# Product keys: the first query piece on the unnormed stream, the rest of the queries between picks

## The diff under test

The queries of head 0 are formed from amp * x, split as it leaves the residual, and are multiplied afterwards by 1/rms and given the product of the shift as a bias (two extra columns carry it). The squares are summed on VectorE, so that one product gives the mean. The keys' load waits for `ho` instead of the finished residual. The first two rows of keys are handled per 128 tokens. h and its split are made after the first indices are out, the first four picks are scored outside the second search, and the queries of the other heads and their weight halves are spread over picks 2 to 49.

```diff
-WHOLE_BY_VECTOR = (2, 4, 6)
+RAW_AT, MEAN_AT = 0, 7
+QUERIES_AT = {1: 2, 2: 5, 3: 12, 4: 22, 5: 31, 6: 40, 7: 49}
+HIGHS_AT = {3: 6, 4: 15, 5: 24, 6: 33, 7: 42}
+LOWS_AT = {3: 9, 4: 18, 5: 27, 6: 36, 7: 45}
...
 TensorE, peer():
-                mean_square("f2", E, m["sq"], DC)
-                unread("f2", E, 10, 7)
+                def raw_queries():
...
+                    for c in range(DC):
...
+                        if c == 6:
+                            mean_of_sum("f2", E, bank("ms:f2", MEAN_AT), m["sq"][:, 0, :])
+                        pe.wait_ge(*at(f"raw_high:{c}"))
+                        product(w_high, m["raw_high"], c, T + 2)
+                        pe.wait_ge(*at(f"raw_low:{c}"))
+                        mm = product(w_high, m["raw_low"], c, T)
...
+                        mm = product(w_low, m["raw_high"], c, T + 2)
...
-                queries(0)
-                turned_rows_of_h(0)
+                raw_queries()
                 pe.wait_ge(keys_in, 16)
-                keyed(0, 5)
-                for i in range(1, 4):
+                unread("f2", E, 3, 6)
+                for t in range(TT):
+                    keyed_first(t)
+                unread("h_f2", E, 12, 6)
+                for i in range(4):
                     turned_rows_of_h(i)
-                for i in (1, 2):
-                    queries(i)
-                    keyed(i, 5 + 2 * (i % 2))
                 for g in range(PICKS):
-                    if g in (2, 14, 26, 38, 50):
-                        queries(3 + g // 12)
-                    if g in (4, 16, 28, 40, 52):
-                        keyed(3 + g // 12, 5 + 2 * ((3 + g // 12) % 2))
+                    for i, at_pick in QUERIES_AT.items():
+                        if g == at_pick:
+                            queries(i)
+                        if g == at_pick + (1 if i < 3 else 2):
+                            keyed(i, 5 + 2 * (i % 2))
...
 VectorE:
-                residual(2, "out2", V, mod_cols(2, 2), FRONT + 24)
+                residual_raw(V, m, mod_cols(2, 2))
...
-                scaled_parts("f2", V, m, xT[:, :, :], m["sq"], m["h_low"])
-                lows(FRONT + 25, 2)
+                def first_queries():
...
+                    ve.tensor_reduce(bias, raw[:, :, T:T + 2], AX_X, ALU.add).then_inc(*V.up())
+                    ve.wait_ge(*at("rs:f2"))
+                    for t in range(TT):
...
+                        tt(V, dst, raw[:, :, o], m["rs"][:, o].unsqueeze(1).to_broadcast([P, 2, P]), ALU.mult,
+                           *(["free:raw_q:0", "free:raw_q:1"] if t else []))
+                        wait_own(V)
+                        tt(V, dst, dst, bias.unsqueeze(2).to_broadcast([P, 2, P]), ALU.add, f"pq_sb:0:{t}")
...
                     experts(0, 8, 8, ["expert:0:half"], 1)
-                    low_half(2 * FRONT + 52, 2)
-                    low_half(2 * FRONT + 53, 2)
+                    scaled_f2(0, DC)
...
-                    if k == 0:
-                        gated(0)
-                    if k in (1, 2, 4, 6, 8, 10, 12, 14):
-                        scored(k // 2)
-                    if k in (3, 5):
-                        low_half(2 * FRONT + 54 + k // 2 - 1, 2)
-
+                    if k in (1, 4, 8, 12):
+                        scored(4 + k // 4)
+
+                first_queries()
                 searched_first()
+                gated(0)
+                scored(0)
+                parts_of_f2()
+                scored(1)
+                lows(FRONT + 25, 2)
+                scored(2)
+                scored(3)
+                lows(FRONT + 26, 2)
                 searched(1, first_beside)
...
 ScalarE:
-                queries(0)
-                rows_of_h(0)
                 scores_of_keys(0)
-                for i in range(1, 4):
+                shifted_f2(hT, "h")
+                for i in range(4):
                     rows_of_h(i)
-                highs(FRONT + 26, 2)
-                queries(1)
-                scores_of_keys(1)
+                shifted_f2(h_high, "high")
                 exponentials_of_picks(0)
-                highs(FRONT + 27, 2)
-                queries(2)
-                scores_of_keys(2)
...
 GpSimd:
-                gp.wait_ge(*at("x_mixed2"))
+                gp.wait_ge(*at("ho"))
                 gp.dma_start(m["keys"].rearrange("p j k -> p (j k)"), dram["keys"]).then_inc(keys_in, 16)
```

More of the change, by code:

```diff
@@ L638, in plan @@
                 m["hg_stat"] = small[:, 208:232]
+                keys_at = 32768 - 4 * T - SLOT
+                assert a.at <= keys_at + SLOT
+                a.at = keys_at + SLOT
                 m["hoT"] = a.take(4, T)
@@ L667, in plan @@
                 m["diag"] = a.take(DIAGS, P)
+                rows_at = keys_at - (EARLY - 2) * SLOT
+                assert a.at <= rows_at
+                a.at = keys_at + SLOT
                 m["expert"] = a.take(PICKS).bitcast(U32)
                 m["sums"], m["shares"] = a.take(UNITS), a.take(UNITS)
[L670 to L673, removed]
+                late.append(keys_at)
+                m["keys"] = work[:, keys_at:keys_at + SLOT].rearrange("p (j k) -> p j k", j=16)
                 early = [rows_at + k * SLOT for k in range(EARLY - 2)] + [0, SLOT]
@@ L676, in plan @@
                 m["y_nat"] = hT[:, :, :].rearrange("p (t a) n -> p t (a n)", t=TT)
+                wide = DC * (T + 2)
+                m["raw_high"] = work_head[:, m["scratch"]:m["scratch"] + wide].rearrange("p (c n) -> p c n", c=DC)
+                m["raw_low"] = work_head[:, m["scratch"] + wide:m["scratch"] + wide + DC * T] \
+                    .rearrange("p (c n) -> p c n", c=DC)
+                m["query_bias"] = m["shares"][:, 0:2]
             if stage == 3:
@@ L1621, in peer, with product @@
                 m, E = A[2], sig[2, "ffn", "tensor"]
-                mean_square("f2", E, m["sq"], DC)
-                unread("f2", E, 10, 7)
+                def raw_queries():
+                    ps = [bank(f"raw_q:{j}", RAW_AT + j) for j in range(2)]
+                    k, begun = split[2].k("peer_q"), set()
+                    def product(w, x, c, n):
+                        for j in range(2):
+                            at0 = c % 4 * 256 + j * P
+                            mm = pe.matmul(ps[j][:, 0:n], w[:, at0:at0 + P], x[:, c, 0:n], start=(j not in begun),
+                                           stop=True, skip_group_check=True)
+                            begun.add(j)
+                        return mm
+                    for c in range(DC):
+                        q = split[2].turn_of(k, c // 4)
+                        w_high, w_low = high_halves[:, q % HIGHS, :], split[2].at(ring_parts, q)
+                        if c % 4 == 0:
+                            pe.wait_ge(split[2].low, q + 1)
+                        if c == 6:
[4 more added lines that the diff above has]
+                        mm = product(w_high, m["raw_low"], c, T)
+                        if c % 4 == 3:
+                            mm.then_inc(split[2].read, 1)
+                        mm = product(w_low, m["raw_high"], c, T + 2)
+                    mm.then_inc(*used.up("raw_q"))
                 def turned_rows_of_h(i):
@@ L1629, in turned_rows_of_h @@
                         t, c = i // 2, 4 * (i % 2) + j
+                        if i < 2:
+                            pe.wait_ge(*at(f"h:f2:{c}"))
                         mm = pe.transpose(ps[:, j * P:(j + 1) * P], hT[:, c, t * P:(t + 1) * P], ident[:, :])
@@ L1633, in queries @@
                 def queries(i):
-                    columns_of_parts(2, "peer_q", i, h_high, m["h_low"], None if i else "f2", 4 + 2 * (i % 2))
+                    if i == 1:
+                        pe.wait_ge(*at("parts:f2:7"))
+                    columns_of_parts(2, "peer_q", i, h_high, m["h_low"], None, 4 + 2 * (i % 2))
                 def keyed(i, b):
@@ L1645, in keyed, with keyed_first @@
                     mm.then_inc(*E.up(f"ps:{i}"))
+                def keyed_first(t):
+                    ps = bank(f"ps:0:{t}", 5 - t)
+                    pe.wait_ge(*at(f"pq_sb:0:{t}"))
+                    for j in range(2):
+                        mm = pe.matmul(ps[:, j * P:(j + 1) * P], m["pqT"][:, j, t * P:(t + 1) * P], m["keys"][:, j, :],
+                                       start=(j == 0), stop=True, skip_group_check=True)
+                    mm.then_inc(*E.up(f"ps:0:{t}"))
                 def values_of(g):
@@ L1994, in scaled_parts @@
                 ve.wait_ge(*at(f"rs:{tag}"))
-                if tag == "f2":
-                    ve.wait_ge(*at("gains:mod2"))
                 for c in range(DC + 2):
@@ L2001, in scaled_parts @@
                         tt(V, sq[:, c, :], src[:, c, :], m["rs"], ALU.mult, f"scaled:{tag}:{c}")
[L2002 to L2005, removed]
                     if c >= 2:
-                        if tag == "f2" and c - 2 in WHOLE_BY_VECTOR:
-                            ve.wait_ge(*at(f"h:{tag}:{c - 2}"))
```

(119 more changed lines are left out.)

## What the kernel has to compute

```python
# second block, after the mixer; n = 256 tokens, D = 1024, K = 16 picks, 8 heads
x = x + gt_m * y
h = _rmsnorm(x, g_ffn[l]) * (1.0 + sc_f) + sh_f
x = x + gt_f * _peer(h, w_peer_q[l], peer_sub_keys[l], peer_u[l], peer_v[l])

def _peer(h, w_q, sub_keys, u_tab, v_tab):
    q = (xt @ w_q).reshape(n, PEER_HEADS, 2, PEER_QDIM // 2)
    s = jnp.einsum('nhpd,phkd->nhpk', q, sub_keys).astype(jnp.float32)
    s1, i1 = lax.top_k(s[:, :, 0], K)
    s2, i2 = lax.top_k(s[:, :, 1], K)
    comb = (s1[..., :, None] + s2[..., None, :]).reshape(n, PEER_HEADS, K * K)
    cand = (i1[..., :, None] * PEER_NKEYS + i2[..., None, :]).reshape(n, PEER_HEADS, K * K)
    top_s, pos = lax.top_k(comb, K)
    experts = jnp.take_along_axis(cand, pos, axis=-1)
    gate = jax.nn.softmax(top_s, axis=-1).astype(h.dtype)
    # for each token: a = gelu(h . u_tab[expert]); y = sum of gate * a * v_tab[expert]
```

## Where the time went without the edit

| What | before |
|---|---|
| median of 3 runs | 2551.24 us (2548.47 to 2552.76) |
| span of the profiled execution | 2550.8 us |
| PE busy | 2346.9 us (92%) |
| DVE busy | 1299.6 us (51%) |
| ACT busy | 973.7 us (38%) |
| q0, the gathers' queue | 288.65 MB, 27.4% of the engines' span |
| q1, the weight stream | 594.57 MB, 57.6% |

### One profiled run, no edit

How to read it: one execution, slowest core, us unless ns; L and a number is a source line. 1 busy time by engine, 2 the same in 40 slices (tenths; PEclk the granted TensorE clock), 3 DMA queues, 4 the chain that set the end, 5 groups by cost and what they waited for, 6 DMA issues and landing times.

```text
span 2550.8 us, 41793 instructions
## 1 busy us (share of the span) xinstructions
PE 2346.9 (92%) x15831; PEld 1529.0 (60%) x15832; DVE 1299.6 (51%) x3184; ACT 973.7 (38%) x2128; POOL 287.0 (11%) x283
## 2 busy tenths in 40 slices
PE   7999989999999999999999999998788777899998
PEld 5679955555555555555477798552222322398997
DVE  2678632222222222222256667776666665567785
ACT  3454321222211111111144455554344444456774
POOL 0000000000000000000000002444444444100000
PEclk9999999999999999999999999999999999999999
DMA  7758799999999999999967557999999999833553
GB/s 299 291 218 318 291 409 416 428 428 428 428 428 429 428 400 376 429 429 428 421 227 313 209 206 291 420 421 421 421 422 421 421 421 422 350 136 138 178 185 133
DMA packets 94202, 885.08 MB, mean 347 GB/s; under 512 B 10480, under 2 KB 10480, under 8 KB 11376
## 3 DMA queue, kind: packets, MB, share of 16 engines
q1 hardware_dynamic: 54144, 594.57, 57.6%
q0 software_dynamic: 39920, 288.65, 27.4%
HBM read 882.13 MB, written 1.05 MB: 346 GB/s over the span
## 4 chain that ended last, share of the span: by engine, by line
PE 58%; DMA 30%; DVE 5%; ACT 4%; issue 2%; POOL 1%; SPq 0%; ACTq 0%; DVEq 0%; POOLq 0%
PE psum L896 16%; DMA weight_ring<-in_moe_pairs 14%; DMA work<-in_uv,work 13%; PE psum L1193 10%; PE psum L1205 7%; PE psum L1652 7%; PE psum L1746 2%; DMA weight_ring<-in_stream 2%; PE psum L919 2%; PE psum L1147 2%; PE psum L1168 1%; ACT work L3126 1%; PE psum L745 1%; DVE work L2758 1%; DMA work<-in_moe_pairs 1%
## 5 line engine op out<-in xcount | busy, mean ns | idle before, releaser
L1652 PE MATMUL psum<-work 128*128 128x512 f32 x1024 | 499.9, 621 | 114.5 <-ACT work L3618 114.4
L1652 PEld LDWEIGHTS psum<-work 128*128 128x128 f32 x1024 | 180.6, 192 | 424.6 <-ACT work L3618 274.9
L2758 DVE CUSTOM_DVE_ANT_0 work<-work 128x1024 f32<-128x1024 f32 x256 | 313.4, 1224 | 212.6 <-DMA work<-in_uv,work 212.2
L2386 DVE TENSOR_TENSOR work<-psum,work 128x256 f32<-128x256 f32 x132 | 56.1, 425 | 676.4 <-PE psum L1179 676.4
L1193 PE MATMUL psum<-work 128*64 128x256 f32 x3168 | 365.2, 383 | 22.0 <-DMA work<-in_moe_pairs 17.3
L1962 DVE TENSOR_TENSOR ring_parts<-weight_ring,peer_parts 128x1024 fp32r<-128x1024 f32 x226 | 270.5, 1221 | 133.8 <-ACT peer_parts L3194 109.3
L3818 POOL DMA_INDIRECT work<-in_uv,work x256 | 274.5, 1072 | 377.1 <-PE psum L1652 340.2
L1193 PEld LDWEIGHTS psum<-work 128*64 128x64 f32 x3168 | 224.8, 137 | 153.1 <-issue 41.2
L3194 ACT ACTIVATE peer_parts<-weight_ring 128x1024 fp32r<-128x1024 f32 x225 | 231.3, 1053 | 217.2 <-DMA weight_ring<-in_stream 123.0
L1205 PE MATMUL psum<-weight_ring,work 128*64 128x512 f32 x1056 | 244.2, 599 | 15.4 <-DMA weight_ring<-in_moe_pairs 9.3
L3356 ACT ACTIVATE work<-psum 128x256 f32<-128x256 f32 x132 | 50.5, 383 | 331.2 <-PE psum L1193 331.2
(11 more groups left out here) (384 smaller groups left out, 3172.9 us busy)
## 6 DMA issues: line engine op xcount, KB each, us to landing
work<-in_moe_pairs SPq DMA_DIRECT2D x96, 2048.0 KB, 23.4
weight_ring<-in_stream SPq DMA_DIRECT2D x182, 1024.0 KB, 5.0
weight_ring<-in_moe_pairs SPq DMA_DIRECT2D x64, 2048.0 KB, 23.8
chunkbuf<-in_moe_pairs SPq DMA_DIRECT2D x32, 2048.0 KB, 22.4
work<-in_by_vector POOLq DMA_DIRECT2D x12, 1024.0 KB, 8.8
work<-in_uv,work POOLq DMA_INDIRECT x256, 22.6
work<-in_rows POOLq DMA_DIRECT2D x1, 1248.0 KB, 14.0
xT<-in_x POOLq DMA_DIRECT2D x1, 1024.0 KB, 12.2
```

The source lines that it names most:

```text
L1652: mm = pe.matmul(psum[:, 2 * t + h, :], m["diag"][:, g % DIAGS, :], m["rows_of_uv"][row_place[g]][:, D + h * 512:D + (h + 1) * 512], start ...
L2386: ve.tensor_tensor(tb, psum[:, 6, 0:256].rearrange("p (q k) -> p q k", q=4), m["b_gu"][:, slice(b0, b0 + 4) if q is None else bass.ds(b0, ...
L2758: ve.tensor_tensor_reduce(row, row, m["h_nat"][:, t, :], 1.0, 0.0, ALU.mult, ALU.add, m["score"][:, g:g + 1]).then_inc(pick_s, 1)
```

## On the chip

Run time stayed within half a per cent, up by 0.42%.

The changed kernel takes 2562.03 us (median of 5 runs, 2558.25 to 2563.76) where the kernel before takes 2551.24 us. The ratio is 1.0042, with a 95% interval of 1.0031 to 1.0053: slower by 0.42%. The profiled executions lie 9.2 us apart.

The account below looks back on a forecast made before the run. The prediction took the transfers to bound the stage of the picks. From 2551 us it took 6 for the earlier start and added 3.5 for slow gathers: about 2548.5 us, range 2542 to 2555.

Parts of the forecast that it names:

- That the transfers bound the stage: Stage of the picks: DMA engines full from the first gather, so only idle transfer time or an earlier start counts.
- That the first gather comes 6 us earlier: Ahead of the picks: search begins near 1554.5 us, first gather near 1556.6 instead of 1562.60, gaining 6 us.
- That the gathers behind the ninth lose 3 to 4 us: Early picks: inserted queries of heads 1 and 2 slow gathers after the ninth, costing some 3 to 4 us.
- That a wait ahead of the first pick can lower TensorE's clock: TensorE ahead of the first pick: a wait can lower its clock; no separate size in the sum.
- the prediction's worst case: Early picks: lower clock doubles first query inserts, queue empty 12 us, time 2557 us; chance of slower 0.18.
- The strongest way to the other side, 2557 us: Early picks: low clock doubles first query inserts, second search 6 us later, queue empty 12 us; slower 0.18.

Follow-up runs that it names:

- the kernel with both edits: Changed kernel with the second unit's exponentials behind pick 5 and head 3's queries and keys ahead of picks 11 and 12: 2558.70 us, ratio 1.0026.

## Review

### Why the prediction was wrong

**The main cause of the outcome.** The change starts the gathers 7.4 us earlier (1555.20 instead of 1562.60 us) but lets their queue run dry afterwards: between 1572 and 1676 us the transfers move 354 GB/s where they moved 421 before, which is 16.6 us of full transfer lost, in a stage whose length is its bytes. The loss is made by what stands between the first picks: a place takes a new gather only when the value product of its pick is done, and those products came late. Two things are shown by runs. First, the order of small work: with the second unit's exponentials moved from behind pick 7 to behind pick 5 the kernel took 2555.6 us, and with the scores of picks 4 and 5 ahead of the second search as well it took 2552.9 us, 1.0 us more than the kernel before beside it (2551.9 us). Both leave every product and every byte as they are, so 9 of the 10.8 us went by order alone; the transfer lost fell from 16.6 to 8.4 us, which the early start pays for. Second, the length of the inserts, the query products that now stand between picks on TensorE: with the queries of heads 1 and 2 cut to a quarter of their products it took 2555.1 us, with 10.6 us lost. The two shares overlap and can't be added, because the misplaced exponentials waited for such an insert.

**That the transfers bound the stage: right.** The prediction said that the stage ends when its bytes have moved, earlier only by an earlier start and later only by idle transfer time. In every trace the rate from 2000 to 2100 us is 421 or 422 GB/s, and what was lost ahead of 1676 us was not made up.

**That the first gather comes 6 us earlier: right.** Forecast near 1556.6 us, it came at 1555.20; the search, forecast near 1554.5 us, began at 1553.12. The ninth gather, forecast near 1575 us, came at 1575.86.

**That the gathers behind the ninth lose 3 to 4 us: this step failed.** It was the term that decided the sign, and it measured 16.6 us. The prediction counted TensorE's two inserts, whose price it had right (5.73 and 5.72 us, forecast 5.7 each), and the second search's wait for head 1's keys. It left out ScalarE: the exponentials of the second unit, which the change moved from behind pick 4 to behind pick 7, stood behind ScalarE's own 4.92 us wait for head 2's queries, two diagonals and two weight halves, and held VectorE for 6.77 us. Setting this right alone gave 6.5 us. It also took each wait by itself. But eight places are one loop: a score that comes late makes a value product late, that puts the next insert later, and the next keys behind it. With 140 unread matmuls on TensorE ahead of it the first value product came 8.5 us later, the 14th gather 9.3 us later and the last gather still 9.3 us later, all counted from the first gather; the kernel took 2572.1 us, 10.1 us more than the changed one. So there is no slack in the first eight places that would hide such a wait.

**That a wait ahead of the first pick can lower TensorE's clock: the clock was low there, but it struck at another place.** The granted clock was 0.50, the lower of the two levels (1.2 GHz), from 1564 to 1572 us, where TensorE was busy for 0.68 of 8 us. It had fallen earlier, though: its mean was 0.67 from 1560 to 1564 us, where TensorE turned the rows of h and was busy for 3.13 of 4 us. The long wait for the first diagonal came after that fall. The low clock did not double the first insert, as the prediction's worst case had it: that took 5.73 us at full clock. It struck the two value products ahead of it, which took 5.66 us instead of the 3.60 us of the run in which TensorE had been kept busy. The Trainium skill (TensorE: Matmul & The Clock Gate, What's actually happening) names the same two levels and a fall when the engine idles; the trace has both levels, and ahead of its fall a wait of 2.1 us that ended at 1558.24 us.

**The strongest way to the other side, 2557 us: the right side, too small.** It came by clock and inserts, with 12 us of empty queue. The queue was empty for longer, and ScalarE's order was missing from it.

**A theory of mine that fell afterwards.** VectorE's third wait, 6.92 us for the keys of head 3, looked as costly as the second. With head 3's queries one pick earlier it vanished, and the kernel took 2562.6 us; over the 52 us from that wait on the transfers lost only 0.6 us less. In the kernel that reached 2552.9 us the wait is there in full, 6.91 us. A long wait of an engine is a cost only if something that bounds the stage waits for that engine in turn.

**What stays open.** Of the 8.4 us still lost in the best kernel, the inserts are the likely part, since the shortened ones gave 6.9 us; the two were not tried together. Whether a filler just as long as the wait for the first diagonal would win the 2.1 us of low clock wasn't tried either. The 1.3 us behind the stage were not looked into. Whether moving head 3's queries makes the low clock at pick 4 more frequent is open: it was seen in the two traces with that edit, at instructions ahead of the edit's own place, and also in the trace with unread products, which doesn't have the edit.

### What to carry to other kernels

Where a ring of eight buffers feeds a stage that is bound by its transfers, an earlier start is worth only what the first turns of the ring can keep: walk the release of each buffer through all engines in their program order, and add up when the queue is empty. When long work is moved between the first picks, look also at the short operations that stand behind it, above all on the engine that seems idle: exponentials of 0.21 us moved by two picks cost 6.5 us of 10.8, because the engine in between waited for a long insert on TensorE. Fill a wait with work whose inputs are already there (two scores ahead of a search gave 2.7 us) before adding any.

### What the hardware showed that I had not expected

The granted clock is not the same at the same instructions. Across five traces whose programs are alike up to there, the first two value products took 5.66, 5.73, 6.84, 6.02 and 6.89 us, and the value product of pick 4, behind a gap of 2.85 us, took 1.98 us in the changed kernel and in that with the exponentials alone, 3.66 and 3.78 us in the two with head 3's queries earlier, and 3.78 us in that with the unread products. Where transfers have no slack this shows in the stage: the kernel with both edits took 4.3 us more from the first gather to the last than the one with the exponentials alone, and 3.0 us of that are the value product of pick 4 and the first rows of the insert behind it.

A float32 product of 128x128 by ones is two matmuls in the trace, at 16.45 us / 140 = 0.12 us each; counted as one, a filler comes out twice as long as wanted.
